# Seven block products for two of the eleven up chunks in three feed-forward layers of a float32 block

### What does this kernel compute?

```python
def swiglu(h, w_gate, w_up, w_down):            # w_gate, w_up: 1024 x 2816
    return (silu(h @ w_gate) * (h @ w_up)) @ w_down

x = x + 0.5 * swiglu(rms_norm(x, norm_w[i, 0]), ffn_w_gate[i, 0], ffn_w_up[i, 0], ffn_w_down[i, 0])
x = x + mixer(rms_norm(x, norm_w[i, 1]))         # Mamba-2, or latent attention
x = x + 0.5 * swiglu(rms_norm(x, norm_w[i, 2]), ffn_w_gate[i, 1], ffn_w_up[i, 1], ffn_w_down[i, 1])
```

### What does the change do?

In feed-forward layers 1, 2 and 3 the chunks 5 and 6 are computed together. The input is seen as two by two blocks (token tile by half of the rows), the weights as two by two blocks (half of the rows by chunk), and the four output blocks come from seven block products of 12 matmuls each. The sums of the input's blocks (`x_row_sums`) and of the weight blocks (`column_sums`) are made by Vector; the blocks of the weights that enter sums are loaded into an unused part of the hidden layer's buffer beforehand. The seven weight operands are seven units of the ring, four of them made from the sums. The partial results are combined by Vector in `two_u`, `two_w` and `two_y`. The loops over chunks of these three layers are written out. The core of the diff:

```diff
+UPS = (1, 2, 3)
+PAIR = 5
+UP_SEVEN = 2 * PAIR
+TURN_SUMS = range(NC // 2)
...
+            def loads_of_two(f, u0):
+
+                def chunk(m, half, freed=None):
+                    u = u0 + up_unit_of(f, m) + half
+                    load(u, up_unit(f, u, half, m * CW), freed=freed)
+
+                for m in range(2):
+                    chunk(m, 0)
+                    chunk(m, 1)
+                sp.wait_ge(unit_used, u0)
+                load_block(f, b11, 0, PAIR, b11_landed)
+                chunk(2, 0)
+                load_block(f, b12, 0, PAIR + 1, b12_landed)
+                chunk(2, 1)
+                load_block(f, b22a, 1, PAIR + 1, b22_landed, 0, 2)
+                load_block(f, b22b, 1, PAIR + 1, b22_landed, 2, 2)
+                for m in range(3, PAIR):
+                    chunk(m, 0)
+                    chunk(m, 1)
+                u = u0 + UP_SEVEN
+                load(u, up_unit(f, u, 0, PAIR * CW))
+                load(u + 2, up_unit(f, u + 2, 1, PAIR * CW))
+                chunk(PAIR + 2, 0, u - 1)
+                chunk(PAIR + 2, 1, u)
+                load(u + 6, up_unit(f, u + 6, 1, (PAIR + 1) * CW))
+                for m in range(PAIR + 3, NC):
+                    chunk(m, 0)
+                    chunk(m, 1)
...
-                with pe.Fori(0, NC // 2) as i:
-                    for j in range(2):
-                        u, p = u0 + 2 + 2 * j, p0 + 1 + j
-                        for b in range(TB):
-                            claim(p, b, i)
-                        token_unit(u, p, 0, 4, KD, 512, lap=4 * i)
-                        h_turn(k0 + j, i)
-                        token_unit(u + 1, p, 4, 4, KD, 512, lap=4 * i)
-                c.unit, c.pair, c.turn = u0 + 2 * NC, p0 + NC, k0 + NC
+                def chunk(m, turns):
+                    u, p = u0 + up_unit_of(f, m), p0 + m
+                    for b in range(TB):
+                        claim(p, b)
+                    token_unit(u, p, 0, 4, KD, 512)
+                    turns()
+                    token_unit(u + 1, p, 4, 4, KD, 512)
+
+                def two_chunks(n):
+
+                    u, p = u0 + UP_SEVEN, p0 + PAIR
+
+                    def rows(half, tb, kk):
+                        ts = slice(tb * P, (tb + 1) * P)
+                        return xT_hi[:, 4 * half + kk, ts], xT_lo[:, 4 * half + kk, ts]
+
+                    def row_sum(j, kk):
+                        at = slice(kk * P, (kk + 1) * P)
+                        return (rs3_hi[:, at], rs3_lo[:, at]) if j == 3 else (rs_hi[:, j, at], rs_lo[:, j, at])
+
+                    def four(u, o, left, start=True):
+                        pe.wait_ge(lo_ready, u + 1)
+                        for kk in range(4):
+                            w = slice(kk * 512, kk * 512 + 512)
+                            last = product(o, *left(kk), w_hi[:, u % RING, w], w_lo[:, u % RING, w],
+                                           start and kk == 0, kk == 3, skip=True)
+                        last.then_inc(unit_used, 1)
+
+                    claim(p, 0)
+                    four(u, bank(p, 0), lambda kk: rows(0, 0, kk))
+                    claim(p + 1, 1)
+                    pe.wait_ge(rs_lo_ready, n + 1)
+                    four(u + 1, bank(p + 1, 1), lambda kk: row_sum(1, kk))
+                    h_turn(k0 + PAIR - 1)
+                    pe.wait_ge(first_copied, n + 1)
+                    four(u + 2, bank(p, 0), lambda kk: rows(1, 0, kk), start=False)
+                    claim(p, 1)
+                    four(u + 3, bank(p, 1), lambda kk: row_sum(2, kk))
+                    claim(p + 1, 0)
+                    four(u + 4, bank(p + 1, 0), lambda kk: row_sum(0, kk))
+                    pe.wait_ge(two_read, 2 * n + 1)
+                    four(u + 5, bank(p, 1), lambda kk: rows(1, 1, kk))
+                    pe.wait_ge(two_read, 2 * n + 2)
+                    four(u + 6, bank(p + 1, 1), lambda kk: row_sum(3, kk), start=False)
+
+                def two_turns(n):
+                    k, up = k0 + PAIR, slice(CW, 2 * CW)
+                    acc_done(pe, p0 + PAIR, 0)
+                    pe.wait_ge(two_hidden, 3 * n + 2)
+                    turn([(ft * T + tb * P, (two_w[:, CW + ft * P:CW + (ft + 1) * P] if tb else
+                                             h[:, 0, ft * P:(ft + 1) * P]))
+                          for ft in range(2) for tb in range(TB)], k)
+                    pe.wait_ge(two_hidden, 3 * n + 3)
+                    turn([(ft * T + tb * P, (two_y if tb else two_u)[:, CW + ft * P:CW + (ft + 1) * P])
+                          for ft in range(2) for tb in range(TB)], k + 1)
+
+                if f in UPS:
+                    n = UPS.index(f)
+                    for m in range(1, PAIR):
+                        chunk(m, lambda: h_turn(k0 + m - 1))
+                    two_chunks(n)
+                    chunk(PAIR + 2, lambda: two_turns(n))
+                    for m in range(PAIR + 3, NC):
+                        chunk(m, lambda: h_turn(k0 + m - 1))
+                else:
+                    with pe.Fori(0, NC // 2) as i:
+                        for j in range(2):
+                            u, p = u0 + 2 + 2 * j, p0 + 1 + j
+                            for b in range(TB):
+                                claim(p, b, i)
+                            token_unit(u, p, 0, 4, KD, 512, lap=4 * i)
+                            h_turn(k0 + j, i)
+                            token_unit(u + 1, p, 4, 4, KD, 512, lap=4 * i)
+                c.unit, c.pair, c.turn = u0 + up_units(f), p0 + NC, k0 + NC
...
+                if u in made_up:
+                    act.wait_ge(up_sums_made, made_up[u] + 1)
+                    act.wait_ge(unit_used, u - RING + 1)
+                    for at, src in up_sum_pieces(u):
+                        inst = act.activation(w_hi[:, u % RING, at], src, ACT.Copy)
+                    inst.then_inc(hi_ready, 1)
+                    return
...
+                def rs_high(n):
+                    act.wait_ge(rs_made, n + 1)
+                    act.activation(rs_hi[:], rs_sum[:], ACT.Copy)
+                    act.activation(rs3_hi[:], rs3_sum[:], ACT.Copy).then_inc(rs_hi_ready, 1)
+
+                def chunk(m):
+
+                    gate(m - 1)
+                    split_to(u0 + up_unit_of(f, m + 1) + 2)
+                    turned_high(m - 1)
...
+                def two_chunks(n):
+                    u, p = u0 + UP_SEVEN, p0 + PAIR
+                    gate(PAIR - 1)
+                    split_to(u + 4)
+                    act.wait_ge(unit_used, u + 1)
+                    act.activation(two_u[:], bank(p, 0), ACT.Copy).then_inc(first_copied, 1)
+                    split_to(u + 5)
+                    hidden_high(PAIR - 1, 2 * (PAIR - 1))
+                    split_to(u + 6)
+                    act.wait_ge(unit_used, u + 3)
+                    gate_of(bank(p, 0), 0)
+                    split_to(u + 8)
+                    act.wait_ge(two_read, 2 * n + 2)
+                    gate_of(two_y, 1)
+                    split_to(u + 9)
+                    acc_done(act, p, 1)
+                    act.wait_ge(two_hidden, 3 * n + 1)
+                    gate_of(two_w, 1)
+                    acc_done(act, p + 1, 1)
+                    acc_done(act, p, 0)
+                    gate_of(two_u, 0)
+
+                if f in UPS:
+                    n = UPS.index(f)
+                    rs_high(n)
+                    for m in range(1, PAIR):
+                        chunk(m)
+                    two_chunks(n)
+                    row_copy(PAIR // 2)
+                    row_sums_high(PAIR // 2)
+                    split_to(u0 + up_unit_of(f, PAIR + 3) + 2)
+                    hidden_high(PAIR, 2 * PAIR)
+                    turned_high(PAIR + 1)
+                    for m in range(PAIR + 3, NC):
+                        chunk(m)
+                else:
+                    with act.Fori(0, NC // 2) as i:
...
+                if u in made_up:
+                    for at, src in up_sum_pieces(u):
+                        inst = dve.tensor_tensor(w_lo[:, u % RING, at], src, w_hi[:, u % RING, at].bitcast(F32),
+                                                 ALU.subtract)
+                    inst.then_inc(lo_ready, 1)
+                    return
...
+                def x_row_sums():
+
+                    turn_done(dve, k0 - 2)
+                    turn_done(dve, k0 - 1)
+                    link(dve.tensor_tensor(x_sum[:], xT_hi[:].bitcast(F32), xT_lo[:].bitcast(F32), ALU.add))
+
+                    def block(tb, half):
+                        return x_sum[:, 4 * half:4 * half + 4, tb * P:(tb + 1) * P]
+
+                    r = [heads(v, 4) for v in (rs_sum[:, 0, :], rs_sum[:, 1, :], rs_sum[:, 2, :], rs3_sum[:])]
+                    dve.tensor_tensor(r[0], block(0, 0), block(1, 0), ALU.subtract)
+                    link(dve.tensor_tensor(r[1], block(1, 0), block(1, 1), ALU.subtract))
```

(250 more changed lines are left out.)

22 lines of the change are left out of this document (12 added, 10 removed).

### What does the profiler show before the change?

The page is one execution under the profiler, slowest core; times in us unless marked ns, Lnnn a source line. Parts: engine busy times, 40 slices in busy tenths (PEclk is TensorE's granted clock), DMA queues, the critical chain, the costliest instruction groups (busy, mean ns, idle before and its releaser), DMA issues.

```text
span 1270.7 us, 18476 instructions
## 1 busy us (share of the span) xinstructions
PE 1255.8 (99%) x6862; PEld 1079.0 (85%) x6862; DVE 873.0 (69%) x1077; ACT 726.9 (57%) x969; POOL 129.1 (10%) x206
## 2 busy tenths in 40 slices
PE   8999999999999999999999999999999999999997
PEld 7888888999888888888888888888888888999896
DVE  5756796777896556688655598785655598766654
ACT  7555455568884545554555455974655455534564
POOL 3000001017740000000000000730000001000000
PEclk9999999999999999999999999999999999999999
DMA  9665376464546555457556455422556448763421
GB/s 306 199 197 182 133 236 198 168 209 142 169 170 209 164 186 176 139 192 238 184 174 197 165 183 201 176 83 87 185 176 215 164 166 232 202 197 138 174 87 50
DMA packets 180829, 224.04 MB, mean 176 GB/s; under 512 B 8857, under 2 KB 132094, under 8 KB 180766
## 3 DMA queue, kind: packets, MB, share of 16 engines
q1 hardware_dynamic: 178590, 218.01, 52.0%
q10 hardware_dynamic: 1888, 5.01, 1.1%
q0 software_dynamic: 288, 0.15, 0.0%
HBM read 222.06 MB, written 1.08 MB: 176 GB/s over the span
## 4 chain that ended last, share of the span: by engine, by line
PE 85%; DVE 6%; ACT 4%; issue 2%; DMA 1%; SPq 1%; POOL 0%; DVEq 0%; POOLq 0%; ACTq 0%
PE acc L668 25%; PE acc L670 25%; PE acc L669 25%; PE tr L685 4%; DVE w_lo L2167 2%; ACT w_hi L1496 1%; PE tr L1032 1%; ACT xT_hi L1518 1%; PE aux L1193 1%; DMA raw<-in_ffn_w_up 1%; PE acc L1174 1%; ACT junk L1572 0%; DMA raw<-in_ffn_w_down 0%; PE tr L668 0%; PE aux L668 0%
## 5 line engine op out<-in xcount | busy, mean ns | idle before, releaser
L2167 DVE TENSOR_TENSOR w_lo<-raw,w_hi 128x2048 fp32r<-128x2048 f32 (+2 forms) x185 | 415.1, 2270 | 113.6 <-ACT w_hi L1496 113.4
L1496 ACT ACTIVATE w_hi<-raw 128x2048 fp32r<-128x2048 f32 (+1 forms) x204 | 381.1, 1897 | 93.6 <-PE acc L670 75.7
L668 PE MATMUL acc<-w_hi,xT_hi 128*128 128x512 f32 (+2 forms) x914 | 362.1, 396 | 0.9 <-DVE w_lo L2872 0.4
L670 PE MATMUL acc<-w_hi,xT_lo 128*128 128x512 f32 (+2 forms) x914 | 354.5, 388 | 0.0
L669 PE MATMUL acc<-w_lo,xT_hi 128*128 128x512 f32 (+2 forms) x914 | 353.7, 387 | 0.0
L668 PEld LDWEIGHTS acc<-w_hi,xT_hi 128*128 128x128 f32 x914 | 171.7, 188 | 36.2 <-issue 1.6
L670 PEld LDWEIGHTS acc<-w_hi,xT_lo 128*128 128x128 f32 x914 | 171.6, 188 | 35.5
L669 PEld LDWEIGHTS acc<-w_lo,xT_hi 128*128 128x128 f32 x914 | 171.9, 188 | 32.4
L668 PE MATMUL acc<-xT_hi,w_hi 128*128 128x256 f32 (+1 forms) x592 | 167.0, 283 | 0.0
L670 PE MATMUL acc<-xT_hi,w_lo 128*128 128x256 f32 (+1 forms) x592 | 165.9, 281 | 0.0
L669 PE MATMUL acc<-xT_lo,w_hi 128*128 128x256 f32 (+1 forms) x592 | 165.9, 281 | 0.0
(11 more groups left out here) (344 smaller groups left out, 1404.1 us busy)
## 6 DMA issues: line engine op xcount, KB each, us to landing
raw<-in_ffn_w_down SPq DMA_DIRECT2D x88, 512.0 KB, 4.5
raw<-in_ffn_w_gate SPq DMA_DIRECT2D x86, 512.0 KB, 4.1
raw<-in_ffn_w_up SPq DMA_DIRECT2D x86, 512.0 KB, 5.3
raw<-in_ssm_w_in SPq DMA_DIRECT2D x48, 512.0 KB, 4.7
raw<-in_w_in_a SPq DMA_DIRECT2D x64, 256.0 KB, 4.3
raw<-in_ssm_w_out SPq DMA_DIRECT2D x16, 512.0 KB, 4.0
E<-decay_rows ACTq DMA_DIRECT2D x8, 512.0 KB, 5.0
raw<-in_mla_w_out SPq DMA_DIRECT2D x8, 512.0 KB, 3.9
```

The lines of the kernel that those rows point to most:

```text
L668: pe.matmul(o, lh, rh, start=start, stop=False, skip_group_check=skip)
L670: return pe.matmul(o, ll, rh, start=False, stop=stop, skip_group_check=skip)
L1496: inst = act.activation(w_hi[:, u % RING, 0:n], raw[:, u % RING, 0:n], ACT.Copy)
L2167: inst = dve.tensor_tensor(w_lo[:, u % RING, 0:n], raw[:, u % RING, 0:n], w_hi[:, u % RING, 0:n].bitcast(F32), ALU.subtract)
```

### How long did it take before?

| quantity | value |
|---|---|
| median of 3 runs (lowest to highest) | 1272.34 us (1271.69 to 1274.47) |
| profiled execution: time, span | 1272.4 us, 1270.7 us |
| TensorE busy | 1255.8 us, 99% of the span |
| VectorE busy | 873.0 us, 69% |
| ScalarE busy | 726.9 us, 57% |
| granted TensorE clock, mean | 0.999 |
| read from HBM | 222.06 MB, 176 GB/s over the span |

### Faster or slower?

Run time went up by 2.3%.

The changed kernel takes 1300.59 us (median, 1300.34 to 1301.23) against 1272.01 us before in the same measurement: a ratio of 1.0226 with a 95% interval of 1.0214 to 1.0238. The profiled execution took 1300.59 us, its span is 1298.9 us. TensorE runs 36 matmuls fewer (6826 for 6862), and yet the span is 28.2 us longer.

What follows compares the result with a forecast made beforehand. TensorE was taken to bound the stretch: 2.56 us saved per layer, less about 2 us of waits, left 0.6 to 1 us net, 2 to 3 us in all. Forecast 1269.5 us, between 1265.0 and 1275.0.

Steps and rivals of the forecast that it cites:

- most of it falls into chunks 0 to 6, where about 4 us per chunk are free: Vector's new work mostly fits its free time in chunks 0 to 6; Vector arrives about 2 us late at the first product.
- Vector's added load: New Vector work per layer: input sums with low part about 7.7 us, weight sums 9.5, splits 6.9, five reads of 0.7.
- The claim of the second product's bank: At the seven products, after the last `hidden`: a short TensorE wait of about 0.5 us per layer.
- the claim before the chunk that follows the products: Just after the seven products: a short TensorE wait of 0.5 us per layer.
- that chunk's second unit: In the chunk following the products: a TensorE wait of 1.0 us per layer at its second unit.
- The saving: On TensorE, 84 wide matmuls replace 96: 12 x 0.213 = 2.56 us per layer, 7.7 us in three, all on the path.
- three waits: TensorE waits of about 0.5, 0.5 and 1.0 us at and after the products: 2 us lost of 2.56 per layer.
- The strongest way to the other side: Vector reaches the products one split (2.29 us) later, TensorE waits 4.2 us per layer: about 1277 us; slower by over 0.2%: 0.20.

### Why was the prediction wrong?

It was forecast that the kernel would be faster by 2 to 3 us; it became slower by 28.6 us.

- **The main cause** is the order of the work on Scalar and Vector at two places in each of the three layers. At the first, the sums of the input's blocks stand in both programs ahead of what becomes of chunk 0: Scalar's silu (the gate) and Vector's multiplication (`hidden`). TensorE has to transpose that result and waits for it 4.8, 4.8 and 6.2 us; with these sums moved behind that work, and nothing else, the kernel took 1281.4 us. At the second, Vector has the low part of the third product's weights ahead of chunk 4's `hidden`, while Scalar has the gate ahead of the high part that this low part needs; TensorE waits 3.1 us in each layer, and with that one line moved alone the kernel took 1288.1 us. With both moved it took 1267.7 us, 0.28% under the kernel before, with the same work on every engine. So the two orders carry the whole loss.

- **The pauses cost more than their length.** The waits are 25.1 us, the loss of span 28.2 us after a saving of 8.2. With each of the six pauses the granted clock falls to half (twice already inside the pause, otherwise right behind it), and matmuls start 0.43 us apart instead of 0.23. What the saving and the waits leave over, 28.2 + 8.2 - 25.1 = 11.3 us, falls to that: 23.7 us of work at half clock lose 11.9 us by estimate, and with the waits gone the mean clock was back at 0.999. The prediction had no such term; it counted each wait at its length.

- **The step that failed first** is "most of it falls into chunks 0 to 6, where about 4 us per chunk are free". It set Vector's added load, sized well (27.6 us a layer by its terms, 23.9 on the page), against the free time of whole chunks, and so put the loss in those chunks at nothing. It did not follow the two programs up to chunk 0's transposes, the first result there that TensorE waits for. In the first of the three layers Vector was still at the layer's first weights when chunk 0 ended at 429.2, began the input sums at 431.35, and had `hidden` behind them. Scalar stands still for these sums too, for 7.8 us with the gate behind them. When the gate alone was put ahead of them on Scalar, the wait fell from 4.8 to 2.2 us and the kernel took 1287.6 us; the 2.2 us are Vector's part.

- **The claim of the second product's bank**, that is, TensorE's wait until the accumulator that this product fills has been read, was named as a wait of about 0.5 us, "after the last `hidden`". The place and the engine were right, the size was 3.1 us. Vector's low part ahead of `hidden` needs a high part that Scalar makes only after chunk 4's gate. So Vector idled 4.0 us, then took 2.3 us for the low part, and only then did `hidden`.

- **Two other waits** that were forecast, the claim before the chunk that follows the products (0.5 us) and that chunk's second unit (1.0 us), did not show in the profile. Nor was a wait seen between the products after the second.

- **The saving** was sized at 2.56 us a layer from 94 matmuls in 20 us. Eight of these 94 are short transposes; the timeline gives 0.227 us between the starts of wide matmuls, so 2.72 us. The term is right. The net gain of 2 to 3 us that was forecast is near what the kernel with both orders mended gained, 3.4 us of 8.2, but that is luck: the forecast came from three waits of which that kernel has none, and what is lost in the mended kernel is lost elsewhere, 0.55 us of it at the transposes of chunk 3 in two of the layers, the rest not traced.

- **The strongest way to the other side** was in the right direction, Vector too late, but at 1277 us far too small: it added one split of 2.29 us in front of the products and no lower clock.

### What carries over to other kernels?

When work is added to an engine that is not the bottleneck, follow its program and that of each engine it exchanges data with instruction by instruction up to the next result that the bottleneck waits for: an average of free time says nothing about what stands in front of that result. Two engines that serve each other should do the same jobs in the same order: at the start of the products Scalar had the gate first and the split second, Vector the split first, and so it idled 4.0 us with the other job waiting. Price a pause of TensorE at its length plus the slower matmuls after it.

### What did the runs show of the hardware?

TensorE's granted clock fell to half (1.2 instead of 2.4 GHz) with each of its waits of 3.1 us and more inside the changed layers, right behind the wait or, with two of the longer ones, already in it. Matmuls of 512 columns then started 0.43 us apart instead of 0.227. The clock stayed at 1.00 through waits of 0.6 us there. With a wait of 2.2 us, when only Scalar's order at the first place was changed, it stayed at 1.00 in the first two of the layers and went down to 0.76 of full speed in the mean of a 4 us stage in the third, at the same length of wait. Moving one line of Vector's program took away three waits of 3.1 us and brought 12.5 us, not 9.3; putting Scalar's gate ahead of the sums took away 9.2 us of the first waits (4.8, 4.8 and 6.2 down to 2.2 each) and brought 13.0.
